# Differential attention on one core: the scores of block i + 2 are made between the turns of mixture i and its products with v

### What is the reference?

```python
def differential_attention(h, w_qkv, w_o, lam, subln_g, lambda_init):
    ...
    def block(args):                       # one block of 128 queries
        ...
        logits = jnp.einsum('bqhcd,bshcd->bhcqs', qi, k).astype(jnp.float32) - slopes * dist
        a = jax.nn.softmax(logits, axis=-1)
        wmap = a[:, :, 0] - lam_full * a[:, :, 1]          # the mixture of two maps
        return jnp.einsum('bhqs,bshe->bqhe', wmap.astype(v.dtype), v)
```

### What was edited?

The call that makes the scores of block i + 2 moves from ahead of `product(i)` into it: behind the eight transposes of mixture i, ahead of the eight products with v. The instructions, their tiles and their waits are the same; only their order on PE differs. DVE's and ACT's orders are untouched.

```diff
@@ -1370,6 +1370,8 @@
                                 last = pe.transpose(TB[:, b, a * P:(a + 1) * P], mixed[:, i % 2, k * P:(k + 1) * P],
                                                     t.ident[:, :])
                             last.then_inc(m_turned, 1)
+                        if i + 2 < NT:
+                            head_scores(i + 2)
                         if i >= 2:
                             pe.wait_ge(o_ready, n - 1)
                         for k in range(KD):
@@ -1397,8 +1399,6 @@
                     head_scores(1)
                     value_rows(1)
                     for i in range(NT):
-                        if i + 2 < NT:
-                            head_scores(i + 2)
                         if i == 0:
                             pe.wait_ge(v_rows_ready, 2 * h + 2)
                         product(i)
```

### Where does the old version spend its time?

How to read it: one execution, slowest core, us unless ns; L and a number is a source line. 1 busy time by engine, 2 the same in 40 slices (tenths; PEclk the granted TensorE clock), 3 DMA queues, 4 the chain that set the end, 5 groups by cost and what they waited for, 6 DMA issues and landing times. The chain is left out here.

```text
span 2608.2 us, 34410 instructions
## 1 busy us (share of the span) xinstructions
PE 2319.6 (89%) x11464; PEld 1756.5 (67%) x11464; DVE 1870.2 (72%) x2461; ACT 1550.6 (59%) x2036; POOL 294.1 (11%) x258
## 2 busy tenths in 40 slices
PE   7899989579999999929999999998966999999991
PEld 6666658457777777627777777776854777777771
DVE  5675572579889889858556676556257889889885
ACT  5554460448777777725555565545044777777872
POOL 0000020012212101030000000003001222211112
PEclk9999999789999999959999999999987999999996
DMA  3013020479999999852000000002146999999985
GB/s 121 25 54 98 24 73 33 172 254 398 399 396 398 401 397 397 325 175 90 25 25 24 24 24 19 5 24 69 36 172 221 395 396 399 403 398 399 404 351 213
DMA packets 129501, 538.48 MB, mean 206 GB/s; under 512 B 23232, under 2 KB 52032, under 8 KB 80288
## 3 DMA queue, kind: packets, MB, share of 16 engines
q1 hardware_dynamic: 110496, 470.62, 47.2%
q0 software_dynamic: 18944, 67.12, 7.3%
HBM read 487.50 MB, written 50.20 MB: 206 GB/s over the span
## 5 line engine op out<-in xcount | busy, mean ns | idle before, releaser
L1519 DVE TENSOR_TENSOR m_lo_gate<-m_raw_gate,m_hi_gate 128x2048 fp32r<-128x2048 f32 x132 | 297.7, 2290 | 93.4 <-ACT m_hi_gate L1514 82.5
L1519 DVE TENSOR_TENSOR m_lo_up<-m_raw_up,m_hi_up 128x2048 fp32r<-128x2048 f32 x128 | 292.4, 2284 | 3.4 <-ACT m_hi_up L1514 3.2
L1514 ACT CAST m_hi_down<-m_raw_down 128x2048 fp32r<-128x2048 f32 x124 | 236.2, 1906 | 87.7 <-PEq L859 43.2
L1519 DVE TENSOR_TENSOR m_lo_down<-m_raw_down,m_hi_down 128x2048 fp32r<-128x2048 f32 x124 | 279.3, 2283 | 4.0 <-ACT m_hi_down L1514 3.8
L1514 ACT CAST m_hi_up<-m_raw_up 128x2048 fp32r<-128x2048 f32 x128 | 244.4, 1911 | 24.2 <-DMA m_raw_up<-in_moe_w_up_dram 24.1
L1514 ACT CAST m_hi_gate<-m_raw_gate 128x2048 fp32r<-128x2048 f32 x132 | 247.0, 1908 | 8.2 <-DMA m_raw_gate<-in_moe_w_gate_dram 8.1
L1633 PE MATMUL m_G<-m_hi_gate,m_x_hi 128*96 128x512 f32 x512 | 204.8, 400 | 16.0 <-DVE m_x_lo L1743 16.0
L1633 PE MATMUL m_U<-m_hi_up,m_x_hi 128*96 128x512 f32 x512 | 205.2, 401 | 0.0
L1634 PE MATMUL m_G<-m_hi_gate,m_x_lo 128*96 128x512 f32 x512 | 204.1, 399 | 0.0
L1635 PE MATMUL m_G<-m_lo_gate,m_x_hi 128*96 128x512 f32 x512 | 202.2, 395 | 0.0
L1634 PE MATMUL m_U<-m_hi_up,m_x_lo 128*96 128x512 f32 x512 | 201.8, 394 | 0.0
(11 more groups left out here) (381 smaller groups left out, 4908.6 us busy)
## 6 DMA issues: line engine op xcount, KB each, us to landing
m_raw_gate<-in_moe_w_gate_dram SPq DMA_DIRECT2D x128, 1024.0 KB, 11.3
m_raw_up<-in_moe_w_up_dram SPq DMA_DIRECT2D x128, 1024.0 KB, 12.7
m_raw_down<-in_moe_w_down_dram SPq DMA_DIRECT2D x124, 1024.0 KB, 11.9
out_rows<-m_y POOLq DMA_DIRECT2D x64, 384.0 KB, 7.8
a1n_rows<-in_diff_w_qkv_dram SPq DMA_DIRECT2D x21, 512.0 KB, 5.4
out_rows<-a0n_gain SPq DMA_DIRECT2D x1, 8064.0 KB, 36.8
x_res<-in_x_dram SPq DMA_DIRECT2D x4, 1024.0 KB, 9.7
a0n_rows<-in_swa_w_o_dram SPq DMA_DIRECT2D x8, 512.0 KB, 3.4
```

Source lines behind the costliest of these rows:

```text
L1514: act.copy(self.hi[w][:, cut], self.raw[w][:, cut]).then_inc(self.hi_done[w], 1)
L1519: eng.tensor_tensor(self.lo[w][:, cut], self.raw[w][:, cut], self.hi[w][:, cut].bitcast(F32), ALU.subtract)\
```

### How fast was the old version?

| what | before |
|---|---|
| median of 3 runs | 2614.51 us (2610.89 to 2615.88) |
| the profiled execution | 2610.06 us, span 2608.2 us |
| PE busy over the span | 2319.6 us (89%) |
| DVE busy over the span | 1870.2 us (72%) |
| ACT busy over the span | 1550.6 us (59%) |
| the heads' stretch, 1200 to 1802 us | PE 563.40, DVE 381.89, ACT 341.43 us busy |
| granted PE clock in that stretch | 1.00 |

### Faster or slower?

Slower: a run takes 3.0% more time than it did.

The changed kernel takes 2693.47 us (median of 5 runs, 2689.22 to 2695.11) against 2614.51 us: a ratio of 1.0302, 95% interval 1.0291 to 1.0313, 79 us slower. The profiled execution has a span of 2691.4 us, 83.2 us more than before.

A forecast was written before the change was run, and what follows sets the result against it. PE and DVE were taken as both nearly full, with DVE idling in a closed chain through PE's scores; 8.4 to 8.6 us a head, about 68 us for eight heads, gave 2683 us, range 2668 to 2704 us.

The forecast's parts named there:

- The closed chain: In a head, mix(i), turns(i), scores(i+2), biased_scores(i+2), mix(i+1) become one chain; DVE idles 1.8 us more in blocks 2, 3, 5.
- The gap's size: DVE's gap from the end of mix(i): 0.06, about 0.9 and about 1.3 us, 2.3 us in place of 0.48.
- The blocks: Extra DVE gap: about 1.1 us in block 4, 0.5 in block 1, 1.4 in block 0.
- Eight times the same: Each of eight heads loses 8.4 to 8.6 us, and all of it reaches the end: about 68 us.
- The clock: More idle time on PE could lower its granted clock, 1.00 in this stretch, and enlarge the loss; chance one in ten.
- The way to the other side: PE alone sets pace, DVE has slack: 0.33 us in six blocks of eight heads, 2599 us; faster by over 0.2%: 0.02.

### Why was the prediction right, and which term it left out?

The forecast was 2683 us with a range of 2668 to 2704 us; the kernel took 2693.47 us.

**The closed chain: right, and the main cause.** The prediction said that five steps would become one chain: DVE mixes the two softmax maps of block i, PE turns the mixture (eight transposes), PE makes the scores of block i + 2, DVE adds the bias to these scores, and DVE makes the next mixture. DVE would stand idle in it, although the edit fills a short wait of PE. Measured: DVE was idle 115.9 us ahead of the biased scores, all of it for scores, against 37.2 us before; these 78.7 us are nearly all of the 83.2 us by which the profiled span grew. The chain costs 66 to 68 of the 79 us that the kernel lost, and the clock the rest. With the same place on PE, but the scores of one block further on (and those of block 2 ahead of the loop), so that the chain is open, the kernel took 2599.33 us. With the scores of one of the two maps back ahead of the turns, so that DVE always has something to start on, it took 2636.82 us. The Trainium skill, "Trainium Architecture — The Big Picture", section "What this means for kernel authors", says that the engines are independent processors, and that one doesn't hold up another unless there is a semaphore between them. The trace agrees: DVE's new wait of 2.27 us comes through the semaphore on PE's scores, which was there before. No semaphore was added or taken away; the order on PE alone put DVE's own mixture ahead of it.

**The gap's size: right.** Predicted were 2.3 us where DVE had waited 0.48; measured 2.27 us. In the rows it is 0.05 us from the mixture to the turns, 0.85 us for them and 1.36 us for the first map's scores, where 0.06, 0.9 and 1.3 were put in.

**The blocks: right.** In one block DVE also splits weights of the next head, which was to hide part of the gap (1.1 us more forecast, 1.14 measured). In block 1 the gap was large already (0.5 and 0.50). In block 0 the scores now come behind PE's wait for the last rows of v (1.4 and 1.53). The sum was 8.4 to 8.6 us a head, and 8.78 is what the rows of the fourth head give.

**Eight times the same: nearly right.** With PE's waits filled, so that the clock stayed at 1.00, seven of the heads lose 8.8 us each, but the last one only 4.5: 66 us, where 68 was forecast. Two things that had lengthened the last head are smaller there in the new order. POOL (the GpSimd engine) also converts tiles in this head, and before, in four of its blocks, a small operation of DVE took 1.28 us instead of 0.17 and ended within 0.03 us of POOL's:

```profile
1770.69 2.36 POOL L427 TENSOR_TENSOR a1n_lo<-a1n_rows,a1n_hi 128x1024 fp32r<-128x1024 f32 x1 [3.45 <-ACT a1n_hi L423]
...
1771.80 1.28 DVE L1251 TENSOR_SCALAR a_neg<-a_top 128x2 f32<-128x2 f32 x1
```

With the new gaps on DVE one such row is left, and these operations take 3.1 us less in the head. And before, the clock was 0.86 in the last 12 us of this head, where the products of block 6 took 3.56 us instead of 2.02; with the idle matmuls it was 1.00 there, worth 1.5 us of DVE's wait ahead of its output.

**The clock: the step that was mis-sized.** The prediction left the fall of PE's clock out of the sum, at one chance in ten. It happened: the granted clock was 1.00 in the mean over the heads' stretch before and 0.97 after, 0.83 to 0.91 in parts of the first head. With six idle matmuls ahead of the turns of blocks 2 to 6 in every head the clock stayed at 1.00 and the kernel took 2680.28 us, so the clock's share is about 11 us (the ratios to the kernel before, 1.0302 and 1.0261). That is about the distance of the forecast of 2683 us from the measured 2693.47. The turns and the scores lie in the chain, so what the clock slows there reaches DVE: in the first head one set of turns took 1.97 us instead of 1.09, and the gap of DVE behind it was 3.82 us instead of 2.27. The Trainium skill, "TensorE: Matmul & The Clock Gate", section "What's actually happening", says that the clock is set by how busy PE has been recently. The trace agrees: the clock fell in the kernel where PE waited about 2.1 us ahead of the turns of five blocks in a head (1.5 to 2.5 us in the first), and stayed up where the idle matmuls left 0.6 to 1.1 us of these waits. It didn't fall everywhere: three heads of the changed kernel, with the same waits, took the 86.1 to 86.2 us of full clock.

**The way to the other side.** The prediction's strongest rival had PE alone setting the pace, with 0.33 us a block to win, 2599 us. It didn't come true: PE's wait for ACT's copies was filled, and nothing was won. That the kernel with the scores of one block further ahead takes 2599.33 us is a coincidence of numbers. It gains 1.8 us a head, and 1.5 us of that is one gap of DVE, behind mixture 1, which went from 1.77 to 0.30 us. So DVE's waits set the pace there too, and not six short waits of PE.

### What carries over to other kernels?

Before work of a busy engine is moved into its short wait, ask who needs that work next and what it now stands behind. Here a wait of 0.33 us of PE, for ACT's copies, was filled with the scores that DVE would start on next, and they came behind a result of DVE itself. Fill such a wait with work that is needed one block later (here 13 us faster than the kernel before, with the scores of block i + 3), and judge the new order by the idle time of the engine that takes the result. When the new order leaves the matmul engine waiting inside a chain, put a term for its clock into the sum.

### What was not expected of the hardware?

Extra work made the program faster: 240 matmuls of 512 columns that nobody reads took about 11 us off the changed kernel, as they kept the granted clock at 1.00. And the clock fell where PE had never waited long. In the first head of the changed kernel the turns of block 2 ran slow (1.97 us instead of 1.09) right behind a wait of 2.08 us, the first of that size in the head, and the granted clock of the next 10 us was 0.84, between its two levels. Other heads had the same waits and kept 1.00, so the same order can cost 86.1 us in one head and 90.5 us in another. With the scores put behind the products with v PE waited 3.5 to 4.2 us ahead of the turns of blocks 1 to 6, the mean clock over a head's blocks was 0.83, and the products of blocks 0 to 5, in the chain there, took 2.9 to 3.8 us instead of 2.0.
